# A retention kernel's sample states: VectorE and a DMA broadcast in the place of two masked matmuls

## The chip, the cores and the metric

The kernel runs on the 8 cores of one Trainium2 chip. Each core takes one prompt of 2048 tokens and 16 of the 128 one-token samples; the cores exchange nothing. The metric is the device time of the slowest core in microseconds (us).

## The reference

One layer of a hybrid decoder, for prompts and samples with the same weights. What matters here is the retention branch, with 4 heads, key width 256 and value width 512. For a prompt it goes in chunks of 128 tokens; for a sample it is one step from a state that is given and returned:

```python
def step(state, qkv):                       # a chunk of L tokens; L = 1 for a sample
    scores = einsum('bthd,bshd->bhts', qc, kc) * intra_decay
    o = einsum('bhts,bshv->bthv', scores, vc) + einsum('bthd,bhdv->bthv', qc, state) * q_decay
    new_state = chunk_decay * state + einsum('bthd,bthv->bhdv', kc * k_decay, vc)
```

For a sample the last line is S' = gamma_h * S + k v^T with k of 256 values (already divided by 16) and v of 512. A state is 256 x 512 in float32, 512 KB, and a core has 16 samples x 4 heads = 64 of them. Each is read from HBM, updated, multiplied by its q for the sample's output, and written to HBM. Behind the retention come the gated MLP branch, the merge and the feed-forward part, which the change does not touch.

## The kernel before

Each engine runs one written-out program; semaphores tie them together (`wait_ge`), and each engine executes strictly in its order. The retention stage is a loop of 64 steps, n = 16*h + c: head h, chunk c of the prompt. Into step n the program also weaves the work on sample state number n, which is sample c of head h. The stage lies between about 60 us and 600 us of the span.

TensorE in step n (line numbers of the profile): the scores of chunk n (L445), the value projection of the next chunk (L316), two transposes of k (L455, they wait for VectorE's masked scores `scm_ok`), the chunk's output (L465 and L470, waiting for `go_ok` of the step before), the chunk's state increment into PSUM banks 4 and 5 (L478), in 40 of the 64 steps a projection of q and k (L309), the gate projection (L316), the sample output of state n-1 (L399), and two masked matmuls (L507). For these, `ksel` holds the sample keys of the head with all rows but that of sample c multiplied by 0; its product with the sample values is k v^T of the one sample, written into banks 4 and 5 too. A step with a projection of q and k is called long here, the others short.

VectorE in step n: the masked scores (L1067), the sample state n-1 (`sample_state`, L1022: state times gamma plus banks 4 and 5), the prompt state (L1096), the gated output (L1103, waits for `o_rs` from GpSimd), and in a long step the rotation of q and k (L1007, L1008 from PSUM, then L1014, L1015 from SBUF to SBUF). ScalarE casts and evacuates; it also casts state n-1 for the sample output (L765) and, once in a head, copies the sample values `vbs` (L796) and keys `ksv` (L801).

GpSimd (POOL) in step n: `ksel` for sample c (L1340), then the reciprocal root for chunk n's output (`rstd`, L1319 and L1322; it waits for ScalarE's squares), in head 0 also the one for x, and at chunks 1, 5 and 9 the issue of a weight load (L1298).

SyncE (SP) in step n issues, in this order: in head 0 a load of x, the transposing move of output n-1 (`go_move`), the store of state n-1 (`st_store`), the load of state n+1 (`st_load`, into one of three buffers `SD`, when the store of n-2 has landed), and sometimes a load of the rotary table.

## Time and profile before

| | |
|---|---|
| time, median of 3 runs | 1563.55 us (1562.97 to 1563.77) |
| the profiled execution's own time | 1562.69 us |
| its span (core 5, the slowest) | 1561.1 us; the cores lie between 1553.8 and 1561.1 us |
| busy: TensorE / VectorE / ScalarE / GpSimd | 1476.4 (95%) / 705.9 (45%) / 516.9 (33%) / 239.6 us (15%) |
| queue q1 (SP and ScalarE DMAs) / q0 (GpSimd DMAs) | 114.71 MB / 46.66 MB |
| state load, state store: to landing, median | 5.4 us, 4.0 us |

The time is that of the whole execution; the span runs from the first to the last instruction of one core, and 1.6 us lie around it. The page has one line for each engine's busy time, then the span in 40 slices. TensorE reads 9 tenths or more in nearly all slices from the fourth on, with its clock at 9 tenths or more; the DMA engines are 6 to 9 tenths busy in the first 16 slices, which hold the retention stage, and mostly below 4 behind them.

### The profile page before, as it was taken

The numbers are of one execution on the slowest core, as the hardware profiler recorded it, in microseconds if no ns is written. First come the engines' busy times: TensorE is split into PE (matmuls) and PEld (weight loads), VectorE is DVE, ScalarE is ACT, GpSimd is POOL, SyncE is SP. The second block draws the span as 40 slices with busy tenths as digits, with TensorE's granted clock in tenths as the row PEclk, the third lists the DMA queues.
The fourth block names the chain that finished last, engine by engine and source line by source line (L and its number), as shares of the span: only waits on it lengthen the run. The fifth ranks groups of instructions, "written<-read, shape, count | busy, mean of one in ns | idle before, by whom it ended". The sixth has DMA issues, their size and how long they took to land.

```text
span 1561.1 us, 23353 instructions; the slowest of 8 cores (1553.8 to 1561.1 us)
## 1 busy us (share of the span) xinstructions
PE 1476.4 (95%) x7960; PEld 728.5 (47%) x7960; DVE 705.9 (45%) x850; ACT 516.9 (33%) x913; POOL 239.6 (15%) x442
## 2 busy tenths in 40 slices
PE   2789999999999999999999989999999999999997
PEld 1334434344444434555555445545554555455543
DVE  1556666666665763111246654455224221322246
ACT  2357455445455454111244521145110111011122
POOL 2223122222222221000123310022000000000011
PEclk9999999999999999999999999999999999999999
DMA  9489679868867778341220083053143330330013
GB/s 187 112 191 234 160 174 197 208 176 168 205 185 186 184 189 195 47 62 21 39 34 12 1 133 58 1 140 97 35 59 49 55 55 6 49 55 1 1 61 157
DMA packets 136852, 163.05 MB, mean 104 GB/s; under 512 B 39264, under 2 KB 94944, under 8 KB 136736
## 3 DMA queue, kind: packets, MB, share of 16 engines
q1 hardware_dynamic: 84816, 114.71, 25.8%
q0 software_dynamic: 51488, 46.66, 22.1%
q8 instruction: 67, 1.10, 0.3%
q14 instruction: 49, 0.40, 0.1%
q10 hardware_dynamic: 432, 0.18, 0.1%
HBM read 155.63 MB, written 44.17 MB: 128 GB/s over the span
## 4 chain that ended last, share of the span: by engine, by line
PE 90%; DMA 2%; issue 2%; DVE 2%; ACT 2%; POOL 1%; SPq 0%; ACTq 0%; POOLq 0%; DVEq 0%
PE PS L316 14%; PE PS L700 10%; PE PS L685 10%; PE PS L689 10%; PE PS L309 7%; PE PS L377 7%; PE PS L641 4%; PE PS L365 4%; PE PS L604 3%; PE PS L598 3%; PE PS L545 3%; PE PS L559 3%; DMA GT<-xp 2%; PE PS L478 2%; PE PS L399 2%
## 5 line engine op out<-in xcount | busy, mean ns | idle before, releaser
L316 PE MATMUL PS<-W,XT 128*128 128x512 bf16 (+1 forms) x1088 | 258.5, 381 | 0.8 <-ACT TM L742 0.7
L1244 DVE TENSOR_TENSOR MT<-PS,TM 128x384 bf16<-128x384 f32 (+2 forms) x110 | 64.6, 587 | 238.7 <-PE PS L689 235.1
L685 PE MATMUL PS<-XT,W 128*128 128x384 bf16 (+2 forms) x880 | 171.5, 338 | 0.3 <-ACT XT L936 0.3
L689 PE MATMUL PS<-XT,W 128*128 128x384 bf16 (+2 forms) x880 | 171.5, 338 | 0.0
L948 ACT ACTIVATE TM<-PS 128x384 f32<-128x384 f32 (+2 forms) x110 | 56.7, 516 | 346.1 <-PE PS L685 284.7
L700 PE MATMUL PS<-W,MT 128*128 128x512 bf16 (+1 forms) x748 | 162.3, 379 | 0.0
L316 PEld LDWEIGHTS PS<-W,XT 128*128 128x128 bf16 (+1 forms) x1088 | 101.8, 98 | 111.0 <-issue 9.3
L309 PE MATMUL PS<-XT,W 128*128 128x384 bf16 (+2 forms) x640 | 124.3, 350 | 3.5 <-ACT XT L728 3.5
L1319 POOL TENSOR_TENSOR stat<-stat,cstt 128x1 f32<-128x1 f32 (+1 forms) x119 | 25.3, 213 | 623.9 <-ACT TM L820 311.2
L377 PE MATMUL PS<-GT,W 128*128 128x384 bf16 (+2 forms) x640 | 118.2, 338 | 0.0
L689 PEld LDWEIGHTS PS<-XT,W 128*128 128x128 bf16 x880 | 86.1, 98 | 67.4
L685 PEld LDWEIGHTS PS<-XT,W 128*128 128x128 bf16 x880 | 85.9, 98 | 67.5 <-issue 0.7
L700 PEld LDWEIGHTS PS<-W,MT 128*128 128x128 bf16 (+1 forms) x748 | 72.4, 97 | 89.7 <-issue 2.6
L1096 DVE SCALAR_TENSOR_TENSOR TM<-TM,PS 128x1024 f32<-128x1024 f32 x60 | 73.1, 1219 | 84.7 <-PE PS L478 84.7
L1253 DVE TENSOR_TENSOR GT<-PS,GT 128x1024 f32<-128x1024 f32 x48 | 58.8, 1225 | 75.7 <-PE PS L700 75.7
L309 PEld LDWEIGHTS PS<-XT,W 128*128 128x128 bf16 x640 | 64.2, 101 | 59.8 <-issue 10.3
L742 ACT ACTIVATE TM<-PS 128x512 bf16<-128x512 f32 x64 | 38.2, 597 | 145.2 <-PE PS L316 145.2
L377 PEld LDWEIGHTS PS<-GT,W 128*128 128x128 bf16 x640 | 62.6, 98 | 49.2 <-issue 0.2
L1051 DVE TENSOR_TENSOR MT<-PS,TM 128x384 bf16<-128x384 f32 (+2 forms) x40 | 23.5, 588 | 136.9 <-PE PS L377 136.9
L1022 DVE SCALAR_TENSOR_TENSOR MT<-MT,PS 128x1024 f32<-128x1024 f32 x64 | 77.5, 1210 | 1.9 <-PE PS L507 1.7
L598 PE MATMUL PS<-XT,W 128*128 128x384 bf16 (+2 forms) x320 | 63.6, 343 | 7.3 <-DVE MT L1171 7.3
L1322 POOL TENSOR_TENSOR stat<-stat,mhalf 128x1 f32<-128x1 f32 (+1 forms) x119 | 67.1, 564 | 17.3 <-POOL stat L1319 0.4
(117 smaller groups left out, 1866.6 us busy)
## 6 DMA issues: line engine op xcount, KB each, us to landing
MT<-st_in SPq DMA_DIRECT2D x64, 512.0 KB, 5.4
rss<-MT SPq DMA_DIRECT2D x64, 512.0 KB, 4.0
W<-w_in POOLq DMA_DIRECT2D x16, 1024.0 KB, 13.9
W<-w_ffn_in POOLq DMA_DIRECT2D x10, 1024.0 KB, 13.7
GT<-xp SPq DMA_DIRECT2D x16, 512.0 KB, 9.4
TM<-xp SPq DMA_DIRECT2D x16, 512.0 KB, 3.5
yp<-TM SPq DMA_DIRECT2D x16, 512.0 KB, 2.7
TM<-cs SPq DMA_DIRECT2D x12, 384.0 KB, 5.0
```

Of the source, the lines that this page charges most:

```text
L309: ins = eng.matmul(PS[:, u, 0:e - a], w[:, kc, kk * 256 + u * 128:kk * 256 + (u + 1) * 128], XT[:, kc, a:e], start=(kc == 0), stop=(kc == 7))
L316: ins = eng.matmul(PS[0:e - a, bank, :], XT[:, kc, a:e], w[:, kc, :], start=(kc == 0), stop=(kc == 7))
L365: ins = eng.matmul(PS[:, ba, 0:e - a], w[:, kc, fl * 128:(fl + 1) * 128], XT[:, kc, a:e], start=(kc == 0), stop=(kc == 7))
L377: ins = eng.matmul(PS[:, br, 0:e - a], w[:, kc, fl * 128:(fl + 1) * 128], GT[:, kh * 8 + kc, a:e], start=(kh == 0 and kc == 0), stop=(kh = ...
L598: ins = eng.matmul(PS[:, ba, 0:e - a], w[:, kc, fl * 128:(fl + 1) * 128], XT[:, kc, a:e], start=(kc == 0), stop=(kc == 7))
L685: ins = eng.matmul(PS[:, pr[0], 0:e - a], w[:, kc, (fl % 4) * 128:(fl % 4 + 1) * 128], XT[:, kc, a:e], start=(kc == 0), stop=(kc == 7))
L689: ins = eng.matmul(PS[:, pr[1], 0:e - a], w[:, kc, (fl % 4) * 128:(fl % 4 + 1) * 128], XT[:, kc, a:e], start=(kc == 0), stop=(kc == 7))
L700: ins = eng.matmul(PS[0:e - a, pr[j], :], MT[:, kc, a:e], w[:, kc, :], start=(kc == 0), stop=(kc == nk - 1))
L1022: STT(out=SD[n % 3], in0=SD[n % 3], scalar=GAM[n // NCH], in1=PS[:, 4:6, :], op0=ALU.mult, op1=ALU.add).then_inc(sst, 1)
L1096: STT(out=S, in0=S, scalar=CD[h], in1=PS[:, 4:6, :], op0=ALU.mult, op1=ALU.add).then_inc(s_up, 1)
L1244: TT(out=MT[:, un[2], a:e], in0=PS[:, pr[1], 0:e - a], in1=SL[gi % 3][:, 0:e - a], op=ALU.mult).then_inc(f_done, 1)
L1322: eng.tensor_tensor(out=st, in0=st, in1=mhalf[0:p, :], op=ALU.pow).then_inc(s_out, 1)
```

## The change

The two masked matmuls, the two transposes of the sample keys for each head, and `ksel` and `ksv` go. In their place:

- ScalarE writes the head's sample keys as columns, `kcol` (128 partitions, 2 halves, 16 samples, float32), straight from the rotated k.
- SP stores the sample values of a head to a scratch tensor in HBM (16 KB, once in a head), waits for that, and in each step loads the row of sample c to all 128 partitions (`vbc`, 128 KB written, two buffers).
- GpSimd multiplies state n by gamma in place (128 x 1024 float32) as its first instruction of step n, when the state's load has landed.
- VectorE adds k times v with two operations of 128 x 512, both tensor inputs in SBUF, with a scalar for each partition.

TensorE's waits for the sample state (`sst`) at banks 4 and 5 become waits for the prompt state (`s_up`).

```diff
@@ sample_v (TensorE) @@
             token_proj(("v", h), 0, 0, NS, vs_full)
-            if due(rot_ok, 10 * h + 2):
-                eng.wait_ge(rot_ok, 10 * h + 2)
-            for hf in range(2):
-                ins = eng.transpose(bfbank(1)[0:NS, hf * 128:(hf + 1) * 128], qkT[(5 * h) % 2][:, 2 + hf, 0:NS], ident[:])
-            ins.then_inc(kts_full, 1)
...
@@ step n (TensorE), before the chunk's state increment @@
-            if due(sst, n):
-                eng.wait_ge(sst, n)
+            if due(s_up, n):
+                eng.wait_ge(s_up, n)
...
@@ end of step n (TensorE) @@
-            if due(ksel_ok, n + 1):
-                eng.wait_ge(ksel_ok, n + 1)
...
-            for hf in range(2):
-                ins = eng.matmul(PS[:, 4 + hf, :], ksel[n % 2][0:NS, hf * 128:(hf + 1) * 128], vbs[0:NS, :], start=True, stop=True)
-            ins.then_inc(skv_full, 1)
...
@@ chunk 0 (ScalarE) @@
-                eng.mul(out=ksv[0:NS, :], in_=bfbank(1)[0:NS, 0:256], mul=1.0 / 16).then_inc(ksv_ok, 1)
+                if due(rot_ok, 10 * h + 2):
+                    eng.wait_ge(rot_ok, 10 * h + 2)
+                if due(sst, n - 16):
+                    eng.wait_ge(sst, n - 16)
+                eng.mul(out=kcol[h % 2], in_=qkT[(5 * h) % 2][:, 2:4, 0:NS], mul=1.0 / 16).then_inc(kc_ok, 1)
...
@@ sample_state(n) (VectorE) @@
-            if due(skv_full, n + 1):
-                eng.wait_ge(skv_full, n + 1)
-            if due(d_si[n % 3], 16 * (n // 3 + 1)):
-                eng.wait_ge(d_si[n % 3], 16 * (n // 3 + 1))
-            STT(out=SD[n % 3], in0=SD[n % 3], scalar=GAM[n // NCH], in1=PS[:, 4:6, :], op0=ALU.mult, op1=ALU.add).then_inc(sst, 1)
+            h, b = divmod(n, NCH)
+            if due(sg_ok, n + 1):
+                eng.wait_ge(sg_ok, n + 1)
+            if due(kc_ok, h + 1):
+                eng.wait_ge(kc_ok, h + 1)
+            if due(d_vb[n % 2], 16 * (n // 2 + 1)):
+                eng.wait_ge(d_vb[n % 2], 16 * (n // 2 + 1))
+            for hf in range(2):
+                ins = STT(out=SD[n % 3][:, hf, :], in0=vbc[n % 2], scalar=kcol[h % 2][:, hf, b:b + 1], in1=SD[n % 3][:, hf, :],
+                          op0=ALU.mult, op1=ALU.add)
+            ins.then_inc(sst, 1)
...
@@ start of step n (GpSimd) @@
-            eng.tensor_scalar(out=ksel[n % 2][0:NS, :], in0=ksv[0:NS, :], scalar1=eye[:, c:c + 1], scalar2=None, op0=ALU.mult).then_inc(ksel_ok, 1)
+            if due(d_si[n % 3], 16 * (n // 3 + 1)):
+                eng.wait_ge(d_si[n % 3], 16 * (n // 3 + 1))
+            eng.tensor_scalar(out=SD[n % 3], in0=SD[n % 3], scalar1=GAM[h], scalar2=None, op0=ALU.mult).then_inc(sg_ok, 1)
...
@@ SP @@
+        def vb_load(n):
+            h, b = divmod(n, NCH)
+            if b == 0:
+                if due(vs_ev, h + 1):
+                    eng.wait_ge(vs_ev, h + 1)
+                eng.dma_start(out=vscr[h], in_=vbs[0:NS, :]).then_inc(d_vs, 16)
+            if due(d_vs, 16 * (h + 1)):
+                eng.wait_ge(d_vs, 16 * (h + 1))
+            if due(sst, n - 1):
+                eng.wait_ge(sst, n - 1)
+            eng.dma_start(out=vbc[n % 2], in_=vscr[h, b:b + 1, :].partition_broadcast(128)).then_inc(d_vb[n % 2], 16)
...
@@ step n (SP) @@
                 cs_load(1)
+            vb_load(n)
             if n > 0:
                 go_move(n - 1)
```

TensorE, end of step 14 and start of step 15. Before:

```order
L399 MATMUL PS<-MT,TM 16x512 [waits sd_bf]
L399 MATMUL PS<-MT,TM 16x512
L507 MATMUL PS<-TM 128x512 [waits ksel_ok,s_up]
L507 MATMUL PS<-TM 128x512
L445 MATMUL PS<-MT 128x128 x2
L316 MATMUL PS<-W,XT 128x512 [waits g_ev,d_w4]
L316 MATMUL PS<-W,XT 128x512 x7
L455 MATMUL PS<-identt,MT 128x128 [waits scm_ok]
L455 MATMUL PS<-identt,MT 128x128
```

After:

```order
L393 MATMUL PS<-MT,TM 16x512 [waits sd_bf]
L393 MATMUL PS<-MT,TM 16x512
L439 MATMUL PS<-MT 128x128 x2
L315 MATMUL PS<-W,XT 128x512 [waits g_ev,d_w4]
L315 MATMUL PS<-W,XT 128x512 x7
L449 MATMUL PS<-identt,MT 128x128 [waits scm_ok]
L449 MATMUL PS<-identt,MT 128x128
```

L507 is gone; the sample output (L399, now L393) is followed at once by the scores of the next chunk (L445, now L439). Nothing else changes place on TensorE.

GpSimd, the weight load at the end of step 1 and all of step 2 (in head 0, so with the root for x). Before:

```order
L1298 DMA W<-w_in 128x8x256 x2
L1340 TENSOR_SCALAR TM<-TM,cstt 16x256 [waits skv_full]
L1319 TENSOR_TENSOR stat<-stat,cstt 128x1 [waits x_sq]
L1322 TENSOR_TENSOR stat<-stat,mhalf 128x1 [waits x_ve]
L1319 TENSOR_TENSOR stat<-stat,cstt 128x1 [waits o_sq]
L1322 TENSOR_TENSOR stat<-stat,mhalf 128x1 [waits o_ve]
```

After:

```order
L1288 DMA W<-w_in 128x8x256 x2
L1328 TENSOR_SCALAR MT<-MT 128x1024 [waits d_si2]
L1309 TENSOR_TENSOR stat<-stat,cstt 128x1 [waits x_sq]
L1312 TENSOR_TENSOR stat<-stat,mhalf 128x1 [waits x_ve]
L1309 TENSOR_TENSOR stat<-stat,cstt 128x1 [waits o_sq]
L1312 TENSOR_TENSOR stat<-stat,mhalf 128x1 [waits o_ve]
```

The first instruction of the step now waits for the state load of that step (`d_si`) and has 128 x 1024 elements where it had 16 x 256. The roots (for x, and for the chunk's output, `o_sq`) stand behind it as before.

SP, the start of the loop. Before:

```order
L1437 DMA GT<-xp 128x1024 [waits xn_ok]
L1443 DMA TM<-cs 128x2x384 [waits rot_p]
L1452 DMA MT<-st_in 128x2x512
L1437 DMA GT<-xp 128x1024 [waits xn_ok]
L1465 DMA_TRANSPOSE GT<-TM 128x4x128 [waits go_ok]
L1458 DMA rss<-MT 128x2x512 [waits sst]
```

After:

```order
L1425 DMA GT<-xp 128x1024 [waits xn_ok]
L1431 DMA TM<-cs 128x2x384 [waits rot_p]
L1453 DMA vscr<-TM 16x512 [waits vs_ev]
L1458 DMA TM<-vscr 128x512 [waits d_vs]
L1440 DMA MT<-st_in 128x2x512
L1425 DMA GT<-xp 128x1024 [waits xn_ok]
L1458 DMA TM<-vscr 128x512
L1465 DMA_TRANSPOSE GT<-TM 128x4x128 [waits go_ok]
L1446 DMA rss<-MT 128x2x512 [waits sst]
```

The load of state 1 (L1452, now L1440) and the second load of x now stand behind the store of the sample values, the wait for it (`d_vs`) and the first broadcast. In every later step one broadcast is added ahead of the transposing move.

## Rows read from the trace of the kernel before

**Rows 1.** The chain that ended last, shares by engine
```profile
PE 90%; DMA 2%; issue 2%; DVE 2%; ACT 2%; POOL 1%; SPq 0%; ACTq 0%; POOLq 0%; DVEq 0%
```

**Rows 2.** Windows of core 5: busy time by engine, granted clock, DMA share, GB/s
```profile
180.00:345.00 165.00, 159.96 (x800) 67.04 (x797) 105.52 (x131) 80.20 (x145) 37.80 (x66) 1.00 0.78 184
```

**Rows 3.** Waits of the TensorE matmuls, 60 to 600 us: total, times, longest
```profile
PE PS L478 <- ACT TM L806: 19.9, 63, 3.5
```

**Rows 4.** Groups by shape, 60 to 680 us: busy, mean ns, idle
```profile
L507 PE MATMUL PS<-TM 16*128 16x512 bf16 x128 | 38.4, 379 | 0.0
...
L1022 DVE SCALAR_TENSOR_TENSOR MT<-MT,PS 128x1024 f32<-128x1024 f32 x64 | 77.5, 1210 | 1.9 <-PE PS L507 1.7 <-issue 0.2
...
L1103 DVE SCALAR_TENSOR_TENSOR TM<-PS,stat,TM 128x512 bf16<-128x512 f32 x64 | 47.9, 749 | 2.9 <-issue 0.8 <-POOL stat L1322 0.3
...
L1340 POOL TENSOR_SCALAR TM<-TM,cstt 16x256 bf16<-16x256 bf16 x64 | 58.9, 921 | 36.1 <-ACT TM L801 35.7
```

**Rows 5.** A small GpSimd operation: duration ns min/median/max, first and last start
```profile
L1382 POOL TENSOR_SCALAR stat<-stat x17: 212/222/1100, 773.2 to 901.7; 128x1 f32<-128x1 f32 x16, 16x1 f32<-16x1 f32 x1
```

**Rows 6.** Timeline of steps 22 and 23: start us, us, instruction, [idle before]
```profile
262.42 0.48 SPq L1452 DMA_DIRECT2D MT<-st_in  x1
...
264.96 0.75 DVE L1103 SCALAR_TENSOR_TENSOR TM<-PS,stat,TM 128x512 bf16<-128x512 f32 x1
...
266.22 0.96 DVE L1007 TENSOR_TENSOR MT<-PS,TM 128x768 f32<-128x768 f32 x1 [0.50 <-PE PS L309]
...
268.14 0.56 DVE L1014 TENSOR_TENSOR MT<-MT 128x384 bf16<-128x384 f32 x1
...
268.23 0.60 PE L507 MATMUL PS<-TM 16*128 16x512 bf16 x2
...
268.62 0.55 DVE L1015 TENSOR_TENSOR MT<-MT 128x384 bf16<-128x384 f32 x1
...
268.76 0.29 PE L445 MATMUL PS<-MT 128*128 128x128 bf16 x2
...
269.24 0.35 DVE L1067 SCALAR_TENSOR_TENSOR TM<-PS,cstt 128x128 bf16<-128x128 f32 x1
...
270.61 0.28 PE L455 MATMUL PS<-identt,MT 128*128 128x128 bf16 x2
...
272.72 0.19 POOL L1319 TENSOR_TENSOR stat<-stat,cstt 128x1 f32<-128x1 f32 x1 [7.09 <-ACT TM L820]
```

**Rows 7.** Landings of state loads: step 23, step 55, all from 60 us
```profile
DMA to landing us min/median/max: 12.0/12.0/12.0
...
DMA to landing us min/median/max: 11.0/11.0/11.0
...
DMA to landing us min/median/max: 4.1/5.4/12.0
```

**Rows 8.** Timeline ahead of step 42, behind a rotation 512 columns wide
```profile
427.64 0.69 DVE L1015 TENSOR_TENSOR MT<-MT 128x512 bf16<-128x512 f32 x1
...
428.24 0.34 DVE L1067 SCALAR_TENSOR_TENSOR TM<-PS,cstt 128x128 bf16<-128x128 f32 x1
...
428.96 0.27 PE L455 MATMUL PS<-identt,MT 128*128 128x128 bf16 x2
```

**Rows 9.** Timeline of a GpSimd operation beside a VectorE operation of two SBUF inputs
```profile
880.21 1.29 DVE L1131 SCALAR_TENSOR_TENSOR GT<-GT,stat,TM 128x1024 f32<-128x1024 f32 x1 [3.12 <-ACT GT L876]
...
880.51 1.03 POOL L1393 TENSOR_TENSOR stat<-stat,cstt 128x1 f32<-128x1 f32 x1
```

**Rows 10.** Timeline of the projection of q and k before and behind a stall
```profile
74.10 2.76 PE L309 MATMUL PS<-XT,W 128*128 128x384 bf16 x16
...
95.00 1.01 PE L478 MATMUL PS<-TM 128*128 128x512 bf16 x2 [3.51 <-ACT TM L806]
...
95.81 5.32 PE L309 MATMUL PS<-XT,W 128*128 128x384 bf16 x16
```

**Rows 11.** DMA issues, 60 to 680 us: a row broadcast to 128 partitions
```profile
TM<-ln_g SPq DMA_DIRECT2D x1, 512.0 KB, 6.8
```

More of the change, by code:

```diff
@@ L124, in build_program @@
     rss = dout("rss", [NS, H, DK, DV]); gmv = dout("gmv", [NS, D])
+    vscr = nc.dram_tensor("vscr", [H, NS, DV], BF16, kind="Internal").ap()
     held = []
@@ L148, in build_program @@
     maskT = cst[:, 0:128]
-    eye = cst[0:16, 144:160]
     MTf = MT[:].rearrange("p a b -> p (a b)")
@@ L184, in build_program @@
     vbs = view(TMf, 20992, [DV], BF16); sgs = view(TMf, 22016, [DV], BF16); gos = view(TMf, 23040, [DV], BF16)
-    ksel = [view(TMf, 24064 + 512 * i, [256], BF16) for i in range(2)]
-    ksv = view(TMf, 25088, [256], BF16); qsel = view(TMf, 25600, [2, 16, 16], BF16)
+    vbc = [view(TMf, 24064, [DV], BF16), view(TMf, 28672, [DV], BF16)]
+    kcol = [view(TMf, 25088 + 128 * i, [2, NS], F32) for i in range(2)]; qsel = view(TMf, 25600, [2, 16, 16], BF16)
     XB = [view(GTf, 33024 + 4096 * i, [D], F32) for i in range(3)]
@@ L226, in build_program @@
     d_go = [sem("d_go0"), sem("d_go1")]; kv_full = sem("kv_full"); s_up = sem("s_up"); sb_ok = sem("sb_ok")
-    vs_full = sem("vs_full"); gs_full = sem("gs_full"); kts_full = sem("kts_full"); vs_ev = sem("vs_ev"); gs_ev = sem("gs_ev")
-    ksv_ok = sem("ksv_ok"); ksel_ok = sem("ksel_ok"); qsel_ok = sem("qsel_ok"); skv_full = sem("skv_full"); sst = sem("sst")
+    vs_full = sem("vs_full"); gs_full = sem("gs_full"); vs_ev = sem("vs_ev"); gs_ev = sem("gs_ev")
+    d_vb = [sem("d_vb0"), sem("d_vb1")]; d_vs = sem("d_vs"); kc_ok = sem("kc_ok"); sg_ok = sem("sg_ok"); qsel_ok = sem("qsel_ok"); sst = sem("sst")
     sd_bf = sem("sd_bf"); so_full = sem("so_full"); os_sq = sem("os_sq"); os_ve = sem("os_ve"); os_rs = sem("os_rs")
@@ L298, in qk_pair @@
                     eng.wait_ge(vs_ev, h + 1)
-                if due(ksv_ok, h + 1):
-                    eng.wait_ge(ksv_ok, h + 1)
             if b == 2 and kk == 0:
@@ L358, in a_unit @@
                 elif k == 2:
-                    if due(sst, N):
-                        eng.wait_ge(sst, N)
+                    if due(s_up, N):
+                        eng.wait_ge(s_up, N)
                 else:
@@ L498, in pe_program @@
                 sample_o(n - 1)
-            if due(ksel_ok, n + 1):
-                eng.wait_ge(ksel_ok, n + 1)
-            if due(vs_ev, h + 1):
-                eng.wait_ge(vs_ev, h + 1)
-            if due(s_up, n + 1):
-                eng.wait_ge(s_up, n + 1)
-            for hf in range(2):
-                ins = eng.matmul(PS[:, 4 + hf, :], ksel[n % 2][0:NS, hf * 128:(hf + 1) * 128], vbs[0:NS, :], start=True, stop=True)
-            ins.then_inc(skv_full, 1)
         a_unit(1, 0)
@@ L793, in act_program @@
                     eng.wait_ge(vs_full, h + 1)
-                if due(skv_full, n):
-                    eng.wait_ge(skv_full, n)
+                if due(d_vs, 16 * h):
+                    eng.wait_ge(d_vs, 16 * h)
                 eng.copy(out=vbs[0:NS, :], in_=PS[0:NS, 0, :]).then_inc(vs_ev, 1)
-                if due(kts_full, h + 1):
-                    eng.wait_ge(kts_full, h + 1)
-                if due(ksel_ok, n):
-                    eng.wait_ge(ksel_ok, n)
-                eng.mul(out=ksv[0:NS, :], in_=bfbank(1)[0:NS, 0:256], mul=1.0 / 16).then_inc(ksv_ok, 1)
+                if due(rot_ok, 10 * h + 2):
[3 more added lines that the diff above has]
+                eng.mul(out=kcol[h % 2], in_=qkT[(5 * h) % 2][:, 2:4, 0:NS], mul=1.0 / 16).then_inc(kc_ok, 1)
             if due(kt_full, n + 1):
@@ L1335, in pool_program @@
             h, c = divmod(n, NCH)
-            if due(ksv_ok, h + 1):
-                eng.wait_ge(ksv_ok, h + 1)
-            if due(skv_full, n - 1):
-                eng.wait_ge(skv_full, n - 1)
-            eng.tensor_scalar(out=ksel[n % 2][0:NS, :], in0=ksv[0:NS, :], scalar1=eye[:, c:c + 1], scalar2=None, op0=ALU.mult).then_inc(ksel_ok, 1)
+            if due(d_si[n % 3], 16 * (n // 3 + 1)):
+                eng.wait_ge(d_si[n % 3], 16 * (n // 3 + 1))
+            eng.tensor_scalar(out=SD[n % 3], in0=SD[n % 3], scalar1=GAM[h], scalar2=None, op0=ALU.mult).then_inc(sg_ok, 1)
             if h == 0 and c + XAHEAD < NT:
```

## The prediction

> **What bounds the kernel now.** I read the shares of the chain that ended last first: TensorE has 90% of it [rows 1]. The windows by stage place the change: in a stretch of the retention loop TensorE is busy for 160 of 165 us at full granted clock, VectorE for 106, GpSimd for 38, and the DMA engines for 0.78 of it [rows 2]. TensorE's waits from 60 to 600 us have one entry of size, L478 on ScalarE, 19.9 us over 63 steps, the longest 3.5 [rows 3]; the change does not touch that pair. So what leaves TensorE's row shortens the stage, as long as the work that others do for a step stays inside that step. Then the timeline of one long step shows how much room they have.
>
> **TensorE, removed.** The masked pair of step 22 starts at 268.23 and the next step's scores at 268.76 [rows 6]: 0.53 us from start to start, less than 2 x 0.38 because matmuls are pipelined [rows 4]. 64 x 0.53 = 34 us. The transposes of the sample keys, 4 pairs, are priced like the pair L455 (0.28 [rows 6]), less the overlap: 4 x 0.2 = 0.8 us. Together -34.7 us if nothing is late. Zero is the other end, where the others set the pace.
>
> **VectorE.** Out: 64 operations of 1.21 us [rows 4]. In: 128 of 128 x 512 with a scalar for each partition; the nearest row is L1103, same form and size, 0.75 us, though one input there is in PSUM [rows 4]. Two in a row overlap by 0.08 (L1014 starts at 268.14, takes 0.56, L1015 starts at 268.62 [rows 6]), so 1.42 for 1.21: +0.2 us a step. VectorE is busy for 64% of the stretch [rows 2], and in a step the operation comes behind the masked scores and ahead of the prompt state's matmuls, where it waits for TensorE; so +0. Uncovered it would be 13 us.
>
> But TensorE now comes 0.53 us earlier to its transposes, which wait for the masked scores. Behind a rotation 384 wide these end at 269.24 + 0.35 = 269.59, and the transposes start at 270.61, after the change at 270.08 [rows 6]: 0.49 of room, of which I count 0.4. Behind one 512 wide they end at 428.58 and the transposes would start at 428.43 [rows 8]; there are 8 of these, 0.15 to 0.45 each with the signal: +2.4 us.
>
> **GpSimd, the term that decides.** The multiplication by gamma is the first instruction of step n, waits for the landing of state n, and the root for chunk n's output is queued behind it. VectorE's gated output waits for that root, the rotation is queued behind the output, the next masked scores behind the rotation, and TensorE's transposes wait for these. Before, GpSimd waited for no load in this loop, and a late state had one more step to arrive.
>
> Its duration T is in no row. From below: 0.92 us, what L1340 takes for a quarter of the elements of a row [rows 4]. From above: L1340's time beyond that of a one-element operation (0.22 [rows 5]), spread over 256 elements, is 2.7 ns for one; 1024 of them and 0.22 make 3.05 us. I take 1.8 us, below the middle, because L1340 also reads a scalar for each partition and converts from and to bf16, which the new one does not. The Trainium skill (GPSIMD Engine Reference, Performance versus the Vector engine) has 1.8 cycles for each element at 1.2 GHz as a tight loop's rate; an estimate from it is 1.5 us and the start, and the sum below would be about 2 us lower by it. No row here shows it.
>
> Loads normally land in time: 4.1 us at least, 5.4 in the median, but 12.0 at most [rows 7]. The load of state 23 is issued at 262.42 and lands 12.0 later, at 274.42; with 0.05 for the signal and T the multiplication ends at 276.3. The root's first half starts at 272.72 now [rows 6]: 3.55 us late, and 0.53 more because TensorE is earlier. Against it stand 0.51 us between the end of the output (264.96 + 0.75) and the rotation (266.22) [rows 6] and the 0.4 above. So TensorE loses 3.55 + 0.53 - 0.9 = 3.2 us there. I did this for all 64 loads, setting landing plus T against the start of the root. Nine are late by more than 1 us: steps 3, 7, 19, 23, 35, 38, 39, 51, 55 by 3.6, 2.9, 4.1, 3.5, 4.2, 1.4, 1.9, 2.4 and 2.5 us (the load of step 55 lands after 11.0 us [rows 7]); they follow the weight loads of chunks 1 and 5. The sum is 26.5, less 9 x 0.4, less 1 for steps 38 and 39, which share a delay: +22 us. With T = 0.92 it is 14 us, with T = 3.05 38 us, since 15 more steps then come late.
>
> A stall has a second price. The matmuls behind the one long wait, 3.51 us, ran 5.32 us where the same 16 take 2.76 [rows 10], and the pair at its end 1.01 where a pair takes 0.6 [rows 6]: 3.0 us for clock lost. Four of the nine stalls are 3 us or longer; I take two at that price: +6, between 0 and 12.
>
> **The shared SBUF port.** At 880 us a one-element GpSimd operation that took 1.03 us began inside a VectorE operation with both inputs in SBUF and ended 0.04 us behind it [rows 9], where its kind takes 0.2 [rows 5]. So GpSimd waits for such an operation. The new operations of VectorE are of this form, and so are L1014 and L1015; GpSimd's waits of up to 1.4 us for the former come early in a step and are covered. Whether VectorE also waits for a long GpSimd operation, no row shows. If it does, it hurts in the rotation: in 17 of the 40 long steps the next load lands between T ahead of L1014 and the end of L1015 (by the same comparison of landings and starts), and the mean delay of 1.1 us less 0.4 of room makes 12 us. I take half, +6, since a delay also pushes the next load out of the way. The Trainium skill (SBUF — State Buffer, Who interferes with whom) says that whichever starts first holds the port for the whole instruction and the other fully blocks, which is the dear end and a rival below; the trace agrees for the one direction.
>
> **DMA and SP.** 64 broadcasts write 64 x 128 KB = 8.4 MB; at 184 GB/s [rows 2] that is 46 us of transfer in 540, and the share of 0.78 rises to about 0.86. The late loads grow by some 0.3 us each: +3 us, between 0 and 10. A broadcast of 512 KB lands in 6.8 us [rows 11], one of 128 KB in less; it is issued a whole step ahead of its use, so it is hidden. SP's order costs more at chunk 0 of a head, where it waits for the copy of the values, the write of 16 KB (about as long as a state store, 4.0 us in the table) and then issues the rest. In head 0 that puts the load of state 1 some 13 us back, in the others 4.5 us; the roots there come at most 1.3 us late, of which 0.9 is room: +1.5 us in all, between 0 and 6.
>
> **The sum** for the profiled execution: -34.7 + 2.4 + 22 + 6 + 6 + 3 + 1.5 = +6.2 us. 1562.7 + 6.2 = 1568.9; the median of the three runs is 0.9 above the profiled execution, so 1569.8, or 1570 us. By its own unknowns (T 1.3 to 2.3, the port 0 to 12) it is 1560 to 1582.
>
> **Rivals.**
> - *The multiplication is short and the port costs nothing.* T is near 0.92 to 1.1: late loads 14 to 16, no clock lost, VectorE never waits, DMA and SP 2: -34.7 + 2.4 + 15 + 2 = -15, so 1549 us. For it: the scalar is a constant and nothing is converted. Against it: nine loads stay late even so. Chance 0.34.
> - *The two cancel.* T near 1.4, one stall with lost clock, half the port: -34.7 + 2.4 + 18.5 + 3 + 4 + 5 = -2, so 1562 us. Chance 0.18.
> - *GpSimd is slow throughout.* T = 3.05: late loads 38, four or more clock losses 12, the port 17 x 1.9 = 32, half of it 16, DMA and SP 8: +42, so 1605 us. It decides from about T = 2.5. For it: the only row of this operation. Chance 0.11.
> - *The port blocks in both directions for whole instructions*, with T = 1.8: 12 for 6, and two more stalls with lost clock: +18, so 1581 us. For it: the one direction that the trace shows. Chance 0.08.
> - *Broadcasts late.* Each lands behind the state load and store on the same engines, and VectorE waits for it: with 0.5 us a step 32 us more, 1600 us. Against it: a whole step of lead. Chance 0.04.
>
> **How the numbers follow.** My forecast has 0.25. Slower: 0.25 + 0.11 + 0.08 + 0.04 = 0.48, of which 0.01 goes to no change. 0.2% is 3.1 us, about what a measurement of this kernel tells from no change. Faster 0.34, same 0.19, slower 0.47. Cases of both signs hold most of the chance, so the range takes in both: from 1543, the first rival with 6 us less of late loads, to 1602, which leaves out the dearest part of the slow GpSimd. The forecast's own range is 1560 to 1582.
>
> **What would show it.** The multiplication's mean duration against 1.8 us is the first row to read. TensorE's groups show whether the pair is gone and whether its transposes now wait for VectorE's masked scores, and for how long, in steps 3, 7, 19, 23, 35, 51 and 55. If late loads are the cause, GpSimd is idle ahead of the multiplication there on a DMA; if the port is, L1014 and L1015 have a spread of durations of a microsecond or more. The prediction is wrong if those steps show no wait, or if TensorE waits in every step for something else.

## The result and the profile after

The changed kernel takes 1621.43 us (median of 4 runs, 1615.82 to 1625.06) where the kernel before takes 1563.66 (1562.97 to 1564.7) on the same chip: a ratio of 1.0366, 95% interval 1.0329 to 1.0403, or 57 us more. I had forecast 1570 us with a range of 1543 to 1602. The direction was the likelier one, the size was far off, and the time lies outside the range. In some executions of any of these kernels one die's cores show a lower granted clock and the time is 4 to 18% longer; the ratios here leave those out.

The page of the kernel after, its parts 1, 2, 4, 5 and 6:

```profile
span 1623.5 us, 23088 instructions; the slowest of 8 cores (1596.4 to 1623.5 us)
...
PE 1473.1 (91%) x7824; PEld 726.8 (45%) x7824; DVE 723.3 (45%) x914; ACT 517.0 (32%) x913; POOL 370.6 (23%) x442
...
PE   2877697899889889999999989999999999999997
...
PEclk9888899999999999999999999999999999999999
...
PE 67%; DMA 13%; DVE 6%; issue 5%; POOL 3%; SPq 3%; ACT 2%; DVEq 0%; ACTq 0%; POOLq 0%
...
L1328 POOL TENSOR_SCALAR MT<-MT 128x1024 f32<-128x1024 f32 x64 | 182.3, 2849 | 270.1 <-DMA MT<-st_in 257.3
...
MT<-st_in SPq DMA_DIRECT2D x64, 512.0 KB, 6.0
...
TM<-vscr SPq DMA_DIRECT2D x64, 128.0 KB, 7.0
```

The first thing to see is that TensorE's share of the chain fell from 90% [rows 1] to 67%, with 13% on DMA that were 2%. The second: TensorE is busy for 1473.1 us, only 3 less than before, though 136 matmuls are gone, since what is left ran longer at a lower clock (slices 2 to 5 show 8 tenths). The third is the multiplication's own row, at 2.85 us in the mean where I had taken 1.8, and idle for 257 us in all for a state's load.

The same windows in both kernels say where the time went (start:end, length, then busy us of TensorE, its weight loads, VectorE, ScalarE, GpSimd; the granted clock; the DMA engines' share; GB/s). First before, core 5, beside [rows 2]:

```profile
60.00:180.00 120.00, 108.77 (x583) 47.83 (x581) 77.31 (x93) 69.64 (x118) 34.26 (x61) 0.97 0.80 190
...
345.00:515.00 170.00, 164.22 (x827) 69.46 (x827) 109.25 (x139) 84.33 (x154) 39.52 (x69) 1.00 0.78 185
515.00:640.00 125.00, 122.44 (x634) 55.55 (x633) 63.71 (x82) 52.83 (x92) 24.38 (x42) 1.00 0.81 182
```

and after, core 6:

```profile
60.00:180.00 120.00, 85.58 (x442) 37.86 (x441) 62.23 (x83) 57.82 (x96) 54.96 (x52) 0.87 0.90 171
180.00:345.00 165.00, 142.88 (x671) 59.86 (x670) 98.28 (x133) 69.64 (x124) 63.03 (x57) 0.95 0.86 173
345.00:515.00 170.00, 153.87 (x751) 64.74 (x750) 112.15 (x154) 81.14 (x145) 75.95 (x66) 0.99 0.79 191
515.00:640.00 125.00, 108.63 (x518) 45.30 (x516) 77.61 (x105) 55.31 (x100) 51.60 (x46) 0.96 0.85 185
```

TensorE is busy for 23 us less in the first window, then 17, 10 and 14. So over a third of it falls into 60 to 180 us, which is head 0, where the prediction has only the load of state 1 and steps 3 and 7. TensorE's waits there (60 to 180 us, core 6) name the reasons:

```profile
PE PS L288 <- DVE GT L975: 22.8, 7, 10.4
PE PS L472 <- ACT TM L790: 9.2, 7, 7.5
```

Before, the first of these waits (L287 there) came to 2.4 us in this window, and the second (L478) to 6.6. From 345 to 660 us they are of another kind:

```profile
PE PS L449 <- DVE TM L1057: 20.4, 10, 5.6
```

L449 is the pair of transposes that waits for the masked scores, the place that the prediction named. L288 is not: these are the transposes of the normalised x of a later chunk, in head 0 alone. Step 9 in the timeline of after (start, duration, engine, line, idle before):

```profile
171.45 2.78 POOL L1328 TENSOR_SCALAR MT<-MT 128x1024 f32<-128x1024 f32 x1 [11.22 <-DMA MT<-st_in]
...
175.27 1.28 DVE L975 SCALAR_TENSOR_TENSOR GT<-GT,stat 128x1024 bf16<-128x1024 f32 x1 [7.34 <-POOL stat L1312]
...
176.70 1.01 PE L288 MATMUL PS<-identt,GT 128*128 128x128 bf16 x8 [10.36 <-DVE GT L975]
```

GpSimd waits 11.22 us for the state and multiplies for 2.78. Only then comes the root of the x normalisation, which in head 0 is queued ahead of the output's root. VectorE needs it for the normalised x, and TensorE idles for 10.36 us. One wait, two things behind it.

The second row, L472, has another cause. Of its 9.2 us, 7.51 are one stall at 97.29 us: the chunk's update waits for ScalarE's L790, and ScalarE had itself waited for a load of x:

```profile
95.53 1.06 ACT L706 ACTIVATE GT<-GT 128x1024 bf16<-128x1024 f32 x1 [7.61 <-DMA GT<-xp]
```

Before, the same place cost 3.51 us, behind 3.83 us of ScalarE's wait for x. That part of the loss is a transfer that landed late, and not GpSimd's order.

Step 19 is one of the prediction's nine late ones, with 4.1 us less 0.4 of room. It came out as the chain had been described (same columns):

```profile
274.33 2.78 POOL L1328 TENSOR_SCALAR MT<-MT 128x1024 f32<-128x1024 f32 x1 [10.95 <-DMA MT<-st_in]
...
274.74 0.60 PE L393 MATMUL PS<-MT,TM 128*16 128x512 bf16 x2
274.96 0.60 ACT L726 ACTIVATE TM<-PS 128x512 bf16<-128x512 f32 x1 [3.32 <-PE PS L315]
...
275.27 0.29 PE L439 MATMUL PS<-MT 128*128 128x128 bf16 x2
...
275.70 1.89 PE L315 MATMUL PS<-W,XT 128*128 128x512 bf16 x8
...
278.24 0.75 DVE L1093 SCALAR_TENSOR_TENSOR TM<-PS,stat,TM 128x512 bf16<-128x512 f32 x1 [6.29 <-POOL stat L1312]
278.58 2.77 POOL L1328 TENSOR_SCALAR MT<-MT 128x1024 f32<-128x1024 f32 x1 [0.60 <-DMA MT<-st_in]
...
280.90 0.56 DVE L998 TENSOR_TENSOR MT<-MT 128x384 bf16<-128x384 f32 x1 [0.17 <-DVE MT L992]
...
282.33 0.37 PE L449 MATMUL PS<-identt,MT 128*128 128x128 bf16 x2 [4.75 <-DVE TM L1057]
...
282.92 1.06 PE L464 MATMUL PS<-TM,MT 128*128 128x512 bf16 x2
```

Load, multiplication, root, gated output (L1093), rotation, masked scores, transposes: 4.75 us of idle TensorE. The pair L464 behind it takes 1.06 us where such a pair takes 0.60; the granted clock from 282.00 to 283.90 us is 0.50. Step 23, whose working the prediction shows (3.2 us), cost 4.19 us in the same way.

How much of the time went to the lower clock can be estimated from TensorE's busy time: 1473.1 us here, and 1451.1 in a run below with the same matmuls, the roots first and no broadcasts (mean clock 0.990 for 0.973). So some 22 us are matmuls that ran slower.

### The profile page after: what moved, and what is told of

Read it like the earlier page. It is cut to its first block, busy times and chain, and to the rows that moved or that the text cites. A ratio compares the mean times of both kernels' runs of the same rounds, so it can differ in the third digit from the quotient of the medians.

```text
span 1623.5 us, 23088 instructions; the slowest of 8 cores (1596.4 to 1623.5 us)
## 1 busy us (share of the span) xinstructions
PE 1473.1 (91%) x7824; PEld 726.8 (45%) x7824; DVE 723.3 (45%) x914; ACT 517.0 (32%) x913; POOL 370.6 (23%) x442
## 3 DMA queue, kind: packets, MB, share of 16 engines
q8 instruction: 65, 1.06, 0.3%
## 4 chain that ended last, share of the span: by engine, by line
PE 67%; DMA 13%; DVE 6%; issue 5%; POOL 3%; SPq 3%; ACT 2%; DVEq 0%; ACTq 0%; POOLq 0%
PE PS L684 10%; DMA MT<-st_in 10%; PE PS L669 9%; PE PS L673 9%; PE PS L371 7%; PE PS L315 5%; PE PS L625 4%; PE PS L359 3%; PE PS L588 3%; PE PS L582 3%; PE PS L308 3%; PE PS L529 3%; PE PS L543 3%; POOL MT L1328 2%; DMA rss<-MT 1%
## 5 line engine op out<-in xcount | busy, mean ns | idle before, releaser
L315 PE MATMUL PS<-W,XT 128*128 128x512 bf16 (+1 forms) x1088 | 266.3, 389 | 10.2 <-ACT TM L726 2.3
L1328 POOL TENSOR_SCALAR MT<-MT 128x1024 f32<-128x1024 f32 x64 | 182.3, 2849 | 270.1 <-DMA MT<-st_in 257.3
L669 PE MATMUL PS<-XT,W 128*128 128x384 bf16 (+2 forms) x880 | 171.5, 338 | 0.3 <-ACT XT L920 0.3
L673 PE MATMUL PS<-XT,W 128*128 128x384 bf16 (+2 forms) x880 | 171.5, 338 | 0.0
L315 PEld LDWEIGHTS PS<-W,XT 128*128 128x128 bf16 (+1 forms) x1088 | 102.3, 99 | 136.0 <-issue 38.4
L308 PE MATMUL PS<-XT,W 128*128 128x384 bf16 (+2 forms) x640 | 125.1, 351 | 1.6 <-ACT XT L712 1.6
L1010 DVE SCALAR_TENSOR_TENSOR MT<-TM,MT 128x512 f32<-128x512 bf16 x128 | 96.2, 792 | 15.9 <-DMA TM<-vscr 15.9
L726 ACT ACTIVATE TM<-PS 128x512 bf16<-128x512 f32 x64 | 38.2, 597 | 153.6 <-PE PS L315 153.6
L1312 POOL TENSOR_TENSOR stat<-stat,mhalf 128x1 f32<-128x1 f32 (+1 forms) x119 | 75.5, 635 | 17.3 <-POOL stat L1309 0.4
```

Source lines behind the costliest of these rows:

```text
L308: ins = eng.matmul(PS[:, u, 0:e - a], w[:, kc, kk * 256 + u * 128:kk * 256 + (u + 1) * 128], XT[:, kc, a:e], start=(kc == 0), stop=(kc == 7))
L315: ins = eng.matmul(PS[0:e - a, bank, :], XT[:, kc, a:e], w[:, kc, :], start=(kc == 0), stop=(kc == 7))
L669: ins = eng.matmul(PS[:, pr[0], 0:e - a], w[:, kc, (fl % 4) * 128:(fl % 4 + 1) * 128], XT[:, kc, a:e], start=(kc == 0), stop=(kc == 7))
L673: ins = eng.matmul(PS[:, pr[1], 0:e - a], w[:, kc, (fl % 4) * 128:(fl % 4 + 1) * 128], XT[:, kc, a:e], start=(kc == 0), stop=(kc == 7))
L1010: ins = STT(out=SD[n % 3][:, hf, :], in0=vbc[n % 2], scalar=kcol[h % 2][:, hf, b:b + 1], in1=SD[n % 3][:, hf, :], op0=ALU.mult, op1=ALU.add)
L1312: eng.tensor_tensor(out=st, in0=st, in1=mhalf[0:p, :], op=ALU.pow).then_inc(s_out, 1)
```

## The experiments

Differences below are (ratio - 1) x 1562 us, with the ratio taken against the kernel before on the same chip.

**The multiplication behind the roots.** The three lines of GpSimd are moved down:

```diff
@@ GpSimd, step n, kernel after @@
-            wait for d_si[n % 3]
-            eng.tensor_scalar(out=SD[n % 3], in0=SD[n % 3], scalar1=GAM[h], ...)
             (root for x in head 0)
             rstd(n, 128, 4 + n % 4, ...)
+            wait for d_si[n % 3]
+            eng.tensor_scalar(out=SD[n % 3], in0=SD[n % 3], scalar1=GAM[h], ...)
```

> The changed kernel with one thing moved: GpSimd multiplies state n by gamma behind the root for chunk n's output in step n, not ahead of it. Nothing is left out. Theory (the roots queued behind the multiplication and its load are what TensorE waits for): the waits of L449 on the masked scores and of L288 on the normed x, 56 us together, go but for a few us, the clock lost behind them comes back (some 35 us), and the time is 1621 less about 80: 1535 to 1550 us. Rival 1 (the 64 broadcasts load the DMA engines and SP's queue): nothing in that changes, at least 1600 us. Rival 2 (VectorE and GpSimd block each other at the SBUF port for 2.8 us at a time): the multiplications only meet other instructions, still above 1590 us.

Ratio 1.0044 (1.0011 to 1.0077), +7 us, where after has +57. Ten executions of this kernel spread from 1560.55 to 1588.84 us, far wider than before's 1559.95 to 1564.3, and the ratio leaves out the three longest; with them it is +12. So 45 to 50 us hang on the order of two things on an engine that is busy for 23% of the span.

The mechanism of the theory held and its time did not: TensorE's two waits went (60 to 600 us: L449 from 26.5 us to 2.1, L288 from 22.8 to 3.9), yet the time is some 19 us above the theory's 1550. GpSimd still waits for loads, 34.3 us in 12 waits (core 1) for 257.3 in 56, but the next root that TensorE's work needs now stands a step behind them. What the rest is made of, the runs without increment and without broadcasts show.

**A quarter of the multiplication.** `SD[n % 3]` becomes `SD[n % 3][:, 0, 0:256]` in that instruction, with the order of after.

> The changed kernel, but GpSimd multiplies only 256 of a state's 1024 columns by gamma (the rest of the decay is left out), so the instruction is about 0.85 us for 2.8, in the same place behind the same wait. Theory (a late load plus T, minus fixed room): each of the nine late loads costs 1.9 us less and the many loads that are late only by T vanish: 1570 to 1590 us. If the duration is all of it: 1545 or less. If only the wait for the load counts: above 1605.

Ratio 1.0178 (1.0134 to 1.0222), +28 us. The instruction's row, duration ns min/median/max, in this kernel:

```profile
L1328 POOL TENSOR_SCALAR MT<-MT x64: 847/856/1334, 46.0 to 616.0; 128x256 f32<-128x256 f32 x64
```

and in after:

```profile
L1328 POOL TENSOR_SCALAR MT<-MT x64: 2767/2777/3467, 46.4 to 659.7; 128x1024 f32<-128x1024 f32 x64
```

From the two, (2777 - 856) / 768 = 2.50 ns for an element of a row and 0.216 us for the rest. 1.92 us less of work in each step gave back 29 us, at the upper end of the theory; the other 16 to 21 of the 45 to 50 stay while the instruction takes only 0.86 us.

**The wait alone, in the kernel before.** One wait ahead of `ksel`:

```diff
@@ GpSimd, step n, kernel before @@
+            if due(d_si[n % 3], 16 * (n // 3 + 1)):
+                eng.wait_ge(d_si[n % 3], 16 * (n // 3 + 1))
             eng.tensor_scalar(out=ksel[n % 2][0:NS, :], in0=ksv[0:NS, :], ...)
```

> The kernel before with one thing added: GpSimd waits for a step's state load at the place where the changed kernel does, ahead of its selection of the key row, and then does that 0.3 us selection and its rotations as before. No multiplication of the state, no broadcasts. Theory (the wait is the smaller part, since it is the late load PLUS 2.8 us of multiplication that passes VectorE's slack): retention steps whose load lands 11 to 14 us after issue hold the rotation's roots back, but 2.5 us less than in the changed kernel; between e4 and e2 in kind: 8 to 20 us slower than before, 1571 to 1583. Rival A (the wait is everything, the multiplication's length nothing): 45 to 58 us slower, 1608 to 1621. Rival B (the wait costs nothing without the multiplication): within 3 us, 1560 to 1566.

Ratio 1.0057 (1.0042 to 1.0073), +9 us, with no broadcasts and 0.9 us of work behind the wait. The theory held in its lower end; the wait is neither all nor nothing. By the run with a quarter of the multiplication, an instruction of 2.8 us adds to this: it lengthens each late load and makes other loads late that came in time.

**No increment at all.** GpSimd's multiplication and the broadcasts go, VectorE multiplies the state by gamma and adds nothing:

```diff
@@ VectorE, sample_state, kernel after @@
-            (two STT: vbc * kcol + SD)
+            STT(out=SD[n % 3], in0=SD[n % 3], scalar=GAM[n // NCH], in1=SD[n % 3], op0=ALU.mult, op1=ALU.max)
```

> What TensorE can give at most: no masked matmuls, no key transposes, no broadcasts, no multiplication on GpSimd; VectorE makes one operation of 128 x 1024 on the state (a factor and a maximum with itself), so the increment is left out. Theory: 34.7 us of TensorE's row less 2 us behind the 512 wide rotations: about 1531 us. If other engines set the pace in many steps, 1545 or more.

Ratio 0.9923 (0.9907 to 0.994), -12 us. This takes the matmuls away and leaves out both GpSimd's multiplication and the broadcasts. My price for the matmuls was 34.7 us, and the theory's 1531 us was built on it. Here two thirds of the expected gain do not exist (half, in the run at -16.7 us below), and neither GpSimd's multiplication nor the broadcasts can explain that.

**One masked matmul of the two.** In the kernel before, `for hf in range(2)` around the masked matmul becomes `range(1)`.

> The kernel before with one of its two masked matmuls left out in each of the 64 steps (the second half of a state's increment is then not made, so the output is not the reference's). Everything else of the kernel before stays: GpSimd's selection of a key row, the reads of the sums by VectorE, no broadcasts. Theory (the pair covered ScalarE's eviction): in e3, where both matmuls were gone, only 12 us of 34 came back, because the value projection behind them waits for ScalarE's eviction of its PSUM bank, which the pair had hidden. One matmul of 0.27 us fills about the hole that is left by the other, so that this kernel should already have nearly all that e3 has: 8 to 12 us faster than before, 1551 to 1555 us. Rival A (the prediction's pricing): each matmul is worth its full 0.265 us, so half of 34: 17 us faster, 1546. Rival B (something else of e3 gave the 12 us, as the wait of VectorE on the sums, and TensorE's matmuls are worth half of that or nothing): 0 to 6 us faster, 1557 to 1563.

Ratio 0.9923 (0.9905 to 0.9941), -12 us, within the theory's 8 to 12: leaving out half of the pair gives as much as leaving out the whole pair gave in the run above. The timelines show it. Before:

```profile
267.70 0.60 PE L399 MATMUL PS<-MT,TM 128*16 128x512 bf16 x2
268.23 0.60 PE L507 MATMUL PS<-TM 16*128 16x512 bf16 x2
268.76 0.29 PE L445 MATMUL PS<-MT 128*128 128x128 bf16 x2
268.88 1.89 PE L316 MATMUL PS<-W,XT 128*128 128x512 bf16 x8
```

and with one masked matmul:

```profile
263.65 0.60 PE L399 MATMUL PS<-MT,TM 128*16 128x512 bf16 x2
264.18 0.39 PE L507 MATMUL PS<-TM 16*128 16x512 bf16 x1
264.50 0.28 PE L445 MATMUL PS<-MT 128*128 128x128 bf16 x2
264.62 1.89 PE L316 MATMUL PS<-W,XT 128*128 128x512 bf16 x8
...
263.87 0.60 ACT L742 ACTIVATE TM<-PS 128x512 bf16<-128x512 f32 x1 [3.32 <-PE PS L316]
```

From the sample output (L399) to the value projection (L316) it is 1.18 us before and 0.97 with one masked matmul. In after, with none, it is again 0.96 (274.74 to 275.70, L393 to L315 in the fence of step 19). The value projection writes the PSUM bank that ScalarE evacuates for the gate (L742, L726 after), and that evacuation ends 0.82 us after the sample output's start. Before, the masked pair stood in this gap and covered it. By this the pair's real price is 0.22 us a step, 64 x 0.22 = 14 us, between the measured 12 and 17. The trace of before has the evacuation's end in the same timeline: L742 starts at 267.92 and takes 0.60, so the value projection, at 268.88, could come 0.2 to 0.3 us earlier and no more.

**The broadcasts alone, in the kernel before.** The writes of the values to HBM and the 64 broadcasts are added; nobody reads them.

> The kernel before with the 4 scratch stores and 64 broadcasts added in the same places of SP's queue; nothing reads what they bring. Theory: they cost under 8 us, since the loads may land later there without holding GpSimd's roots: 1563 to 1571 us. Rival 1 (DMA and SP's queue are the cause): 1590 us or more.

Ratio 1.0055 (1.004 to 1.007), +9 us. I had given them 3 us, with 0 to 10 as bounds, and the theory of this run, under 8, was just passed. The DMA engines' share from 180 to 345 us rose to 0.91 on core 1, from 0.77.

**After without broadcasts; roots first without broadcasts.** In both, `vb_load(n)` is called for n < 2 only, and VectorE waits for no later one.

> The changed kernel with the value broadcasts of the first two steps only; steps 2 to 63 take the values that these two left (so the output is not the reference's), and SyncE no longer waits for a value row. Everything else, the multiplication on GpSimd ahead of the roots and VectorE's increments, stays. Theory (the broadcasts load the DMA queues during retention, as e4 showed for the kernel before with 8.6 us, and here a later state load also costs through GpSimd's wait): 12 to 25 us faster than the changed kernel, 1596 to 1609. Rival A (the broadcasts cost what they cost in the kernel before and no more): 9 us faster, 1613. Rival B (nothing: GpSimd's order is the whole): 1618 to 1624.

> The changed kernel with GpSimd's multiplication behind the rotation's roots (as in e1) and the broadcasts of the first two steps only (steps 2 to 63 take stale values, so the output is not the reference's). Theory (e1's 14 us above the kernel before are the broadcasts' 9 and about 17 lost by GpSimd and VectorE against 12 won on TensorE; without broadcasts 9 to 20 come back): 1557 to 1568 us, above e3's 1551 by what GpSimd's multiplications and VectorE's reads of them cost. Rival A (the multiplications behind the roots cost nothing at all, the broadcasts are all of e1's loss): equal to e3, 1549 to 1553. Rival B (the broadcasts cost nothing here): as e1, 1575 to 1579.

Ratios 1.0151 (1.0132 to 1.0169) and 0.9893 (0.9878 to 0.9909). With the two kernels that have the broadcasts this is a square (us against the kernel before):

| | with broadcasts | without |
|---|---|---|
| multiplication first (as in after) | +57.2 | +23.6 |
| roots first | +6.9 | -16.7 |

Both theories missed on the fast side, by 10 and 12 us. After gains 34 us when the broadcasts go, and roots first without them comes nearest to rival A: GpSimd's multiplications cost nothing there, and it is even 4 to 5 us faster than the kernel without any increment (-12.0); why, no run shows. The order costs 40 us without the broadcasts and 50 with them; the broadcasts cost 24 us with the roots first and 34 in after. So 10 us belong to both. If +6.9 is taken as +12, these are 45, 29 and 5. The likely reading is that a broadcast delays a state's load, and that in after GpSimd passes more of this on; no run isolates it.

The multiplication with the roots ahead of it, in the run without broadcasts (the line's rows, slowest core):

```profile
L1334 POOL TENSOR_SCALAR MT<-MT x64: 2771/2776/2795, 65.2 to 580.1; 128x1024 f32<-128x1024 f32 x64
its engine sat idle before it (us, times) until:
  DMA MT<-st_in: 13.5, 8
```

It takes as long, 64 x 2.78 us, but waits for loads 8 times and for 13.5 us instead of 257. Behind the roots, the load has usually landed; VectorE's increments wait 20.4 us in all for this multiplication, but TensorE's only large wait there is that of before, for ScalarE at the chunk's update (18.3 us, 19.9 before).

**Broadcasts that nobody waits for.** Roots first; the broadcasts of steps 1 to 63 go to buffers of their own.

```diff
@@ VectorE, sample_state @@
-            if due(d_vb[n % 2], 16 * (n // 2 + 1)):
-                eng.wait_ge(d_vb[n % 2], 16 * (n // 2 + 1))
+            if n < 1:
+                eng.wait_ge(d_vb[0], 16)
```

> As e1, but the value broadcasts of steps 1 to 63 land in buffers that nobody reads; VectorE takes step 0's values throughout and waits for no later broadcast (so the output is not the reference's). SyncE issues the same transfers at the same places. It splits the 31 us between e1 (1577) and e8 (1545, without broadcasts). Theory (the transfers themselves: DMA queues at a share of 0.9 instead of 0.77 make state and activation transfers late, and SyncE's waits for the value rows hold what is queued behind them): 1565 to 1577 us, more than half of the 31 us is here already. Rival (VectorE's waits for late broadcasts, 16 us in 6 to 8 waits in e1's rows, are what costs): 1545 to 1558.

Ratio 1.0027 (1.0006 to 1.0049), +4 us: 21 of the 24 us (of 29, if roots first is taken at +12) are there although VectorE waits for none. So it is mainly the transfers, not VectorE's wait for them, that cost; the 3 to 8 us between lie near the noise of these two kernels. State loads of this run and of roots first without broadcasts, each on core 1, issue to landing in us (min/median/max), first this run:

```profile
DMA to landing us min/median/max: 4.3/6.5/18.8
```

then the other:

```profile
DMA to landing us min/median/max: 3.9/5.5/12.3
```

The median rises by 1.0 us, the longest by 6.5. Why the same transfers cost 21 to 24 us here and 9 in the kernel before is not settled. Two things differ. Before, the masked pair also hid small delays behind it; and here GpSimd's multiplication waits for the loads, 34.3 us in roots first and 13.5 without broadcasts, with VectorE's increments behind it. Both are argued, not shown.

**The value row by one matmul.** Roots first, and the value row reaches all partitions through TensorE:

```diff
@@ TensorE, end of step n @@
+            eng.matmul(PS[:, 4, :], ident[0:NS, c:c + 1].to_broadcast([NS, 128]), vbs[0:NS, :], start=True, stop=True)
@@ VectorE, sample_state @@
-                ins = STT(out=SD[n % 3][:, hf, :], in0=vbc[n % 2], ...
+                ins = STT(out=SD[n % 3][:, hf, :], in0=PS[:, 4, :], ...
@@ TensorE, before the chunk's update (both halves) @@
+            if due(sst, n):
+                eng.wait_ge(sst, n)
```

> The full computation: as e1 (GpSimd's multiplication behind the rotation's roots, VectorE's increments with the key columns), but the value row reaches all partitions by one matmul of 512 columns per step, a one-column selection of the sample's row, into PSUM bank 4, which VectorE's increments read; no value broadcasts through DRAM. Theory (e8's 1545 us is what this form has without broadcasts; the added matmul of 0.27 us stands where ScalarE's eviction left about 0.31 us idle, as e5 showed, and so costs next to nothing; VectorE's increments keep their length within 0.1 us): 1544 to 1552 us, 10 to 18 us faster than before. Rival A (the matmul costs its full 64 x 0.27 = 17 us): 1560 to 1565. Rival B (the bank of PSUM, shared with the chunk's own state increment, adds a wait of TensorE on VectorE's late increments): above 1565, with a wait at the chunk's update in the rows of TensorE's waits.

The computation is whole, the ratio 0.9965 (0.9955 to 0.9976), -5.5 us, the first version faster than the kernel before; but not the 10 to 18 us of the theory. TensorE's waits from 60 to 600 us, core 1:

```profile
PE PS L474 <- DVE MT L1017: 14.3, 27, 2.3
PE PS L474 <- ACT TM L797: 12.8, 36, 2.4
```

The first row is rival B in small: the update (L474) writes the bank that VectorE's increments still read.

**The halves swapped.** Only the half that goes to bank 4 needs to wait:

```diff
-            if due(sst, n):
-                eng.wait_ge(sst, n)
-            for hf in range(2):
+            for hf in (1, 0):
+                if hf == 0:
+                    if due(sst, n):
+                        eng.wait_ge(sst, n)
                 ins = eng.matmul(PS[:, 4 + hf, :], kdt...
```

> As e9 and the full computation, but TensorE writes the second half of the chunk's update first, into PSUM bank 5, and waits for VectorE's increments only ahead of the first half, into bank 4, which the increments read. Theory (e9 lies 11 us above e8 because TensorE waited 14.3 us in 27 waits for VectorE's increments ahead of the update; a matmul of 0.27 us in front of each covers up to 0.27 us of it, and the short ones whole): 4 to 7 us faster than e9's 1556.4, 1549 to 1552, and less than 9 us of waits for the increments. Rival (VectorE's order is what is late, and TensorE's waits only move, to the update's reader and the next step): within 2 us of e9, 1554 to 1558.

Median 1547.94 us (1547.61 to 1549.26), ratio 0.9914 (0.9899 to 0.9929), -13.4 us, the fastest whole computation of the study and a little more than the theory's 4 to 7 below the version without the swap. The same rows, slowest core:

```profile
PE PS L475 <- ACT TM L798: 4.9, 8, 1.7
...
PE PS L475 <- DVE MT L1018: 3.1, 4, 1.8
```

27 us of waits have become 8, and the waits for ScalarE (L797, L798) fell as well, which the theory had not said. The distance from the chunk's output to the update shows it. With the halves in order:

```profile
276.96 0.59 PE L464 MATMUL PS<-TM,MT 128*128 128x512 bf16 x2
277.79 0.59 PE L474 MATMUL PS<-TM 128*128 128x512 bf16 x2 [0.23 <-ACT TM L797]
```

and swapped:

```profile
270.64 0.59 PE L464 MATMUL PS<-TM,MT 128*128 128x512 bf16 x2
...
271.36 0.59 PE L475 MATMUL PS<-TM 128*128 128x512 bf16 x2
```

It is 0.83 us with two waits ahead of the first matmul and 0.72 with one. Why the first matmul starts earlier, when ScalarE's scaled copy of k (L797, L798) ends ahead of it in both, was not tested.

## Why the prediction was wrong

Its mechanism, late loads that hold GpSimd's roots, is the measured one. Its sum is 51 us short (+6.2 for +57.2), and the square splits that: broadcasts and SP 29 us (4.5 for 33.6), TensorE with VectorE 16 (-32.3 for -16.7), GpSimd's order with clock and port 6 (34 for 40.3). By its own steps:

- **TensorE, removed, -34.7: mis-sized, 12 to 17 measured.** The number was the start-to-start distance of the pair and its successor, which is right only if the successor's successor can also move. It waits for ScalarE's evacuation of the gate's bank. I had given "zero where the others set the pace" as the other end and not looked for what sets it. This step is 18 to 23 us of the miss.
- **GpSimd, T = 1.8: mis-sized, 2.78 measured.** The only row of this operation gave 3.05 as the upper end, and its 2.7 ns for an element was close to the measured 2.50. I discounted it for a conversion and for a scalar per partition without a row for either. Nearer the row would have been right.
- **Late loads, +22, and lost clock, +6: the mechanism right, the size not.** Behind the multiplications of steps 19, 23, 35, 39, 51 and 55, TensorE stands idle ahead of the next transposes for 4.75, 4.19, 1.76, 2.12, 4.20 and 5.62 us. Of the other three, steps 3 and 7 show at the transposes of x (1.44 and 2.44 us) and step 38 not at all, while steps 6 and 9, which were not among the nine, cost 4.32 and 10.36 there. Two things were left out: the root for x in head 0, which puts TensorE's transposes of x behind the same wait (22.8 us from 60 to 180 us, 2.4 before), and that a stage which loads more makes more loads late. The lost clock is some 22 us by the estimate above, for 6. By the square the order costs 40 us without the broadcasts and 45 to 50 with them; between the terms at T = 1.8 (22 and 6) and at T = 3.05 (38 and 12), the measured T gives some 45, an estimate by interpolation. So the size was missed mostly through T.
- **VectorE, +0, and +2.4 at the 512-wide rotations.** The first held: 736 to 754 ns for an increment in the run with roots first and no broadcasts. The second had little ground, since TensorE comes only 0.22 us earlier and not 0.53, and that run shows no wait of TensorE for the masked scores.
- **The port, +6 (0 to 12): little.** VectorE is held, but for 0.84 us at most in the rotation, and mostly under cover: L998 and L999 take 47.3 us in all (60 to 680 us) where L1014 and L1015 took 44.4, and one of TensorE's waits is for a held L999, 2.66 us at 203.25 us. In the timeline of step 19 L998 ran its usual 0.56 us, 2.3 us after the next multiplication's start. Roots first and no broadcasts, with 64 full multiplications, is the fastest kernel here. The rival of blocking in both directions for whole instructions falls.
- **Broadcasts and SP, +4.5: mis-sized, 34 in after, the largest part of the miss.** The DMA engines were at 0.78, and I charged the added traffic only as 0.3 us on each late load. The broadcast of 128 KB lands in 7.0 us in the median, and the prediction said "in less" than the 6.8 of one of 512 KB. Nor was it always hidden: in after VectorE waits for broadcasts 5 times, 15.9 us in all. The rival of late broadcasts had nearly the price, 32 us, with another mechanism: taking VectorE's waits for them away gains only 3 to 8 us with the roots first.

In the square's terms: -16.7 (TensorE's gain, with the multiplication off the path and no transfers added), +40.3 for the order, +23.6 for the broadcasts, +10.0 for the two together, +57.2. The rival that came nearest is the slow GpSimd, 1605 us. Its mechanism is the measured one, but its number is near partly by luck: 38 + 12 + 16 = 66 us for late loads, clock and port where 40 to 50 are measured, 8 for DMA and SP where 24 to 34 are, and -32.3 for TensorE where -16.7 is.

## What to carry to other kernels

Price the removal of an instruction not by its length but by how much earlier the next instruction with a foreign wait can start: list its waits' ends in the timeline, since removed work may be the cover of an evacuation. Before a wait for a transfer goes onto an engine, list all that is queued behind it, in every stage and not only in the step that repeats most; an engine that is idle for three quarters of the time still sets the pace if the one small result that others need stands behind a load. Put such work last in the step, and where DMA engines are at 0.8, move small operands through an engine with a gap.
